# A front that multiplies the first half of the depth early, and two modulation units summed by TensorE in the attention

**Profile.** One profiled execution on the slowest core, in us unless ns is written; L12 is line 12 of the kernel. 1 busy time (PEld: TensorE's weight loads), 2 busy tenths in 40 slices (PEclk: granted clock), 3 DMA queues, 4 the chain that ended last, 5 costly groups with the idle time before them and its releaser, 6 DMA issues.

```text
span 1604.7 us, 17550 instructions
## 1 busy us (share of the span) xinstructions
PE 1498.1 (93%) x7059; PEld 1237.3 (77%) x7060; DVE 1330.3 (83%) x1206; ACT 991.6 (62%) x893; POOL 48.0 (3%) x46
## 2 busy tenths in 40 slices
PE   2897999998988879999999999999999999999995
PEld 2676778887767767888888888888888888888884
DVE  6885698775887779889889898888888888988996
ACT  2544443334565437777777777777777777777772
POOL 0000030000300003000000000000000000000000
PEclk9999999999999989999999999999999999999998
DMA  9882578884468238999999999999999999999990
GB/s 344 296 317 93 190 245 315 307 287 164 170 209 287 62 133 324 356 359 382 377 349 351 369 353 356 366 355 349 365 357 349 360 365 341 361 364 346 363 365 30
DMA packets 163163, 482.65 MB, mean 301 GB/s; under 512 B 8844, under 2 KB 10988, under 8 KB 163076
## 3 DMA queue, kind: packets, MB, share of 16 engines
q1 hardware_dynamic: 160612, 477.23, 81.2%
q10 hardware_dynamic: 2464, 4.23, 0.8%
HBM read 480.38 MB, written 1.05 MB: 300 GB/s over the span
## 4 chain that ended last, share of the span: by engine, by line
PE 55%; DVE 6%; issue 1%; ACT 1%; DVEq 0%; ACTq 0%
PE bank L1044 17%; PE bank L1046 17%; PE bank L1045 17%; DVE w_lo L1654 4%; PE bank L1117 1%; ACT w_hi L622 1%; PE bank L1441 1%; PE bank L1447 0%; DVE tok L2233 0%; PE bank L1448 0%; DVE hf_lo L1922 0%; DVE stat L1765 0%; DVE y_t L1758 0%; DVE y_t L1745 0%; DVE arena L2171 0%
## 5 line engine op out<-in xcount | busy, mean ns | idle before, releaser
L1654 DVE TENSOR_TENSOR w_lo<-raw,w_hi 128x2048 fp32r<-128x2048 f32 x405 | 931.7, 2328 | 110.7 <-ACT w_hi L622 87.1
L622 ACT ACTIVATE w_hi<-raw 128x2048 fp32r<-128x2048 f32 x336 | 639.6, 1918 | 164.8 <-PE bank L1046 164.8
L1044 PE MATMUL bank<-w_hi,l_hi 128*128 128x512 f32 (+1 forms) x1376 | 547.4, 398 | 29.4 <-DVE w_lo L1654 17.3
L1046 PE MATMUL bank<-w_hi,l_lo 128*128 128x512 f32 (+1 forms) x1376 | 537.5, 391 | 0.0
L1045 PE MATMUL bank<-w_lo,l_hi 128*128 128x512 f32 (+1 forms) x1376 | 537.1, 390 | 0.0
L1044 PEld LDWEIGHTS bank<-w_hi,l_hi 128*128 128x128 f32 x1376 | 261.6, 190 | 86.4 <-issue 24.8
L1046 PEld LDWEIGHTS bank<-w_hi,l_lo 128*128 128x128 f32 x1376 | 261.2, 190 | 55.3
L1045 PEld LDWEIGHTS bank<-w_lo,l_hi 128*128 128x128 f32 x1376 | 261.9, 190 | 51.4 <-issue 0.2
L1044 PE MATMUL bank<-w_hi,hf_hi 128*128 128x512 f32 x528 | 208.6, 395 | 3.6 <-DVE hf_lo L1922 3.0
L1046 PE MATMUL bank<-w_hi,hf_lo 128*128 128x512 f32 x528 | 206.6, 391 | 0.0
L1045 PE MATMUL bank<-w_lo,hf_hi 128*128 128x512 f32 x528 | 206.3, 391 | 0.0
(11 more groups left out here) (256 smaller groups left out, 795.4 us busy)
## 6 DMA issues: line engine op xcount, KB each, us to landing
raw<-in_moe_w_gate SPq DMA_DIRECT2D x112, 1024.0 KB, 7.3
raw<-in_moe_w_up SPq DMA_DIRECT2D x112, 1024.0 KB, 7.3
raw<-in_moe_w_down SPq DMA_DIRECT2D x112, 1024.0 KB, 7.3
raw<-in_ada_w SPq DMA_DIRECT2D x48, 1024.0 KB, 6.1
raw<-in_rec_w_in SPq DMA_DIRECT2D x16, 1024.0 KB, 5.5
raw<-in_attn_w_in SPq DMA_DIRECT2D x12, 1024.0 KB, 5.6
raw<-in_ffn_w_gate SPq DMA_DIRECT2D x11, 1024.0 KB, 5.1
raw<-in_ffn_w_up SPq DMA_DIRECT2D x11, 1024.0 KB, 5.4
```

Of the source, the lines that this page charges most:

```text
L622: act.activation(w_hi[:, m % SPLITS, :], raw[:, raw_i % SLOTS, :], ACT.Copy).then_inc(hi_ready, 1)
L1044: pe.matmul(dst, hi, w_hi_k, start=start, stop=False)
L1046: return pe.matmul(dst, lo, w_hi_k, start=False, stop=stop)
L1654: dve.tensor_tensor(w_lo[:, m % SPLITS, 0:n], raw[:, raw_i % SLOTS, 0:n], w_hi[:, m % SPLITS, 0:n].bitcast(F32), ALU.subtract).then_inc(ra ...
```

**Old kernel.**

| what | value |
|---|---|
| time, median of 3 (lowest to highest) | 1602.72 us (1602.39 to 1607.63) |
| the profiled execution: time, span | 1606.75 us, 1604.7 us |
| busy over the span | PE 93%, DVE 83%, ACT 62%, POOL 3% |
| first 20 us | PE 4.78, DVE 10.13, ACT 1.46 us busy, DMA 301 GB/s |
| 20 to 40 us | PE 6.62, DVE 14.47, ACT 6.48, 387 GB/s |
| 40 to 60 us | PE 12.49, DVE 15.45, ACT 11.22, 294 GB/s |
| 60 to 100 us | PE 40.00, DVE 34.26, ACT 17.40, 298 and 366 GB/s |
| 100 to 120 us | PE 16.94, DVE 19.58, ACT 8.50, 267 GB/s |
| 120 to 140 us | PE 17.59, DVE 8.52, ACT 8.04, 192 GB/s |
| 140 to 160 us | PE 14.31, DVE 11.63, ACT 10.85, 2 GB/s |
| 320 to 1604 us | PE 1233.31, DVE 1088.91, ACT 861.06, 310 GB/s |

**Reference program.**

```python
mods = jnp.einsum('bd,ldm->lbm', jax.nn.silu(c), ada_w) + ada_b[:, None, :]
for i in range(DEPTH):
    shift_m, scale_m, gate_m, shift_f, scale_f, gate_f = jnp.split(mods[i][:, None, :], 6, axis=-1)
    u = x * (1.0 + scale_m) + shift_m
    y = moba_mixer(u, positions, attn_w_in[j], attn_w_out[j])      # layer 0: q, k, v = split(u @ w_in, 3)
    x = layer_norm(ALPHA * x + (1.0 + gate_m) * y, ln_g[i, 0], ln_b[i, 0])
    u = x * (1.0 + scale_f) + shift_f
    ...                                                            # swiglu; then layer 1: hgrn2, mixture of 8 experts
```

**Patch.** The order of the front's parts is written out (`FRONT`): ada 0 and 2 (the first halves of shift and scale) come first, and the first depth halves of qkv 0, 1 and 2 are multiplied with the first half of the modulated `x`, while ada 1 and 3 are summed; the second depth halves follow. `x` is loaded in two transfers behind the fourth and fifth part. Qkv 0 and 1 accumulate in the four `Y_B` banks, qkv 2 in the pair. Ada 8 and 9 are no longer summed by VectorE: inside the first eight steps of the attention TensorE takes one column block each, as eight accumulating matmuls with the raw weights as stationary operand. The calls of ScalarE behind qkv 4 and 5 are as before: `splits.ahead(("qkv", 4))` (to the high half of wo 0's first part) before the four q banks are emptied, `splits.ahead(("qkv", 5), 2)` (to wo 0's second part) before the two v banks, `splits.ahead(("qkv", 5))` (to wo 1's first part) before the four k banks.

```diff
-    s = [("ada", j) for j in range(4)]
-    s += [("qkv", 0), ("qkv", 1), ("ada", 4), ("qkv", 2), ("ada", 5), ("qkv", 3), ("ada", 6),
-          ("qkv", 4), ("ada", 7), ("qkv", 5), ("ada", 8), ("ada", 9), ("wo", 0), ("wo", 1)]
+FRONT = [(("ada", 0), 0), (("ada", 0), 1), (("ada", 2), 0), (("ada", 2), 1),
+         (("qkv", 0), 0), (("ada", 1), 0), (("qkv", 1), 0), (("ada", 1), 1),
+         (("qkv", 2), 0), (("ada", 3), 0), (("ada", 3), 1), (("qkv", 0), 1), (("qkv", 1), 1), (("qkv", 2), 1),
+         (("ada", 4), 0), (("qkv", 3), 0), (("ada", 4), 1), (("qkv", 3), 1),
+         (("ada", 5), 0), (("qkv", 4), 0), (("ada", 5), 1), (("qkv", 4), 1),
+         (("ada", 6), 0), (("qkv", 5), 0), (("ada", 6), 1), (("qkv", 5), 1),
+         (("ada", 7), 0), (("ada", 7), 1), (("wo", 0), 0),
+         (("ada", 8), 0), (("ada", 8), 1), (("ada", 9), 0), (("ada", 9), 1),
+         (("wo", 0), 1), (("wo", 1), 0), (("wo", 1), 1)]
+X_BEHIND = {(("ada", 2), 1): 0, (("qkv", 0), 0): 1}
+ADA_ON_PE = (8, 9)
...
# TensorE
+            def ada_column(a, j):
+
+                if j == 0:
+                    pe.wait_ge(ada_cols_read, a)
+                    for h in range(2):
+                        i = RAW_AT[("ada", a), h]
+                        pe.wait_ge(raw_filled[i % SLOTS], 16 * (i // SLOTS + 1))
+                for kk in range(KD):
+                    w = raw[:, RAW_AT[("ada", a), kk // 4] % SLOTS, kk % 4 * W + j * P:kk % 4 * W + (j + 1) * P]
+                    ins = pe.matmul(SMALL_B[:, j:j + 1], w, ccol[:, kk:kk + 1], start=(kk == 0), stop=(kk == KD - 1))
+                if j == 3:
+                    ins.then_inc(ada_cols_full, 1)
...
-            for u in range(5):
-                project_qkv(u)
-                if u >= 1:
-                    add_partitions(3 + u)
+            for u in range(2):
+                for t in range(NT):
+                    half_product(Y_B[2 * u + t], ("qkv", u), t, 0)
+            add_partitions(1)
+            k_banks = []
+            for t in range(NT):
+                k_banks.append(claim())
+                half_product(k_banks[t], ("qkv", 2), t, 0)
+                if t == 0:
+                    add_partitions(3)
+            turn_rest_of_x(1)
+            for u in range(2):
+                for t in range(NT):
+                    half_product(Y_B[2 * u + t], ("qkv", u), t, 1).then_inc(qk_full, 1)
+            for t in range(NT):
+                half_product(k_banks[t], ("qkv", 2), t, 1).then_inc(pair_full, 1)
+            project_qkv(3)
+            add_partitions(4)
+            project_qkv(4)
+            add_partitions(5)
...
             turn_heads(0)
             project_qkv(5)
-            add_partitions(8)
+            add_partitions(6)
             turn_heads(D)
-            add_partitions(9)
+            add_partitions(7)
             gate_row_product(0)
...
+                if i < 4 * len(ADA_ON_PE):
+                    ada_column(ADA_ON_PE[i // 4], i % 4)
                 if 2 <= i <= NH + 1:
...
# VectorE, behind the rotary
+            ada_part(6, 0)
+            low(5, 0)
+            ada_read(5)
+            ada_part(6, 1)
+            low(5, 1)
             make_diag(0)
-            splits.ahead(("qkv", 5), 1)
-            ada_read(9)
-            fold(0, 0, 3)
+            ada_part(7, 0)
+            ada_read(6)
+            ada_part(7, 1)
+            low(0, 0, "wo")
+            ada_read(7)
...
+                if i in (3, NH):
+                    ada_read(ADA_ON_PE[i // NH])
+
+            fold(0, 0, 3)
```

More of the change, by code:

```diff
@@ L69, in plan_stream @@
 def plan_stream():
-    s = [("ada", j) for j in range(4)]
-    s += [("qkv", 0), ("qkv", 1), ("ada", 4), ("qkv", 2), ("ada", 5), ("qkv", 3), ("ada", 6),
-          ("qkv", 4), ("ada", 7), ("qkv", 5), ("ada", 8), ("ada", 9), ("wo", 0), ("wo", 1)]
+    s = []
     for g in range(len(FGROUPS)):
@@ L90, in parts_of @@
     return 1 if unit[0] in ("gate", "up", "down") and unit[1] == len(FGROUPS) - 1 else 2
-RAW = [(u, h) for u in plan_stream() for h in range(parts_of(u))]
+FRONT = [(("ada", 0), 0), (("ada", 0), 1), (("ada", 2), 0), (("ada", 2), 1),
[8 more added lines that the diff above has]
+X_BEHIND = {(("ada", 2), 1): 0, (("qkv", 0), 0): 1}
+ADA_ORDER = [0, 2, 1, 3] + list(range(4, DEPTH * ADA_UNITS))
+ADA_ON_PE = (8, 9)
+RAW = FRONT + [(u, h) for u in plan_stream() for h in range(parts_of(u))]
 for h in range(2):
@@ L278, in trunk_kernel @@
         hf_hi_ready = sem("hf_hi_ready")
-        x_loaded = sem("x_loaded")
+        x_loaded = [sem(f"x_loaded{t}") for t in range(NT)]
         smalls_loaded = sem("smalls_loaded")
@@ L296, in trunk_kernel @@
         pair_free = sem("pair_free")
+        xturn_full = sem("xturn_full")
+        xturn_read = sem("xturn_read")
+        qk_full = sem("qk_full")
+        qk_read = sem("qk_read")
         rotated = sem("rotated")
@@ L392, in trunk_kernel @@
         PAIR_AT, n = {}, 0
-        for stage, count in (("mod0", 4), ("qk", 8), ("v0", 2), ("turn_q", 4), ("v1", 2), ("turn_k", 4),
+        for stage, count in (("mod0", 2), ("qk", 4), ("v0", 2), ("turn_q", 4), ("v1", 2), ("turn_k", 4),
                              ("gate_row0", 2), ("scores", NH), ("gate_row1", 2), ("rec", 16), ("turn_ks", 4), ("intra", NH), ("turn_o", 4), ("gate_row2", 2),
@@ L421, in used @@
             if kind == "qkv":
-                first = {4: PAIR_AT["v0"], 5: PAIR_AT["v1"]}.get(a, PAIR_AT["qk"] + NT * a)
+                if a < 2:
+                    return qk_full, NT * (a + 1)
+                first = {4: PAIR_AT["v0"], 5: PAIR_AT["v1"]}.get(a, PAIR_AT["qk"] + NT * (a - 2))
                 return pair_full, first + NT
@@ L463, in ahead, with upto @@
             def ahead(self, unit, more=3):
-                last_part = SPLIT_AT[unit, parts_of(unit) - 1] + more
+                self.upto(SPLIT_AT[unit, parts_of(unit) - 1] + more)
+            def upto(self, last_part):
                 while self.next <= last_part:
@@ L512, in _ @@
                 sp.dma_start(dst, src).then_inc(raw_filled[i % SLOTS], 16)
-                if i == 1:
-                    sp.dma_start(x_t[:], x[0].rearrange("(t p) d -> p t d", p=P)).then_inc(x_loaded, 16)
+                if (unit, h) in X_BEHIND:
+                    t = X_BEHIND[unit, h]
+                    sp.dma_start(x_t[:, t, :], x[0, t * P:(t + 1) * P, :]).then_inc(x_loaded[t], 16)
             def expert_weights(p):
@@ L595, in _ @@
             whole_x(0, x_t, early_rows, [(gate_full, NT)] * NT)
-            whole_x(1, x_t, early_rows, [(pair_full, rec_at(3) + 1)] * NT)
+            whole_x(1, x_t, early_rows, [(zturn_full, zturn(2, NT - 1, 1))] * NT)
             pool.wait_ge(gcum_ready, 1)
@@ L699, in deviation, with modulate_x @@
                 act.activation(stat[:, t, 14:15], stat[:, t, 13:14], ACT.Sqrt).then_inc(std_ready, 1)
-            splits.ahead(("qkv", 0), 0)
-            act.wait_ge(ada_cols_read, 4)
+            def modulate_x(t, half):
+                if half == 0:
+                    b, read = pair_take(), pair_free
+                else:
+                    act.wait_ge(xturn_full, t + 1)
+                    b, read = TURN_B, xturn_read
+                ks, ts = slice(4 * half, 4 * half + 4), slice(t * P, (t + 1) * P)
+                for j in range(4):
+                    k = 4 * half + j
+                    ins = act.activation(big_a[:, k, ts], b[:, j * P:(j + 1) * P], ACT.Identity,
+                                         scale=modc[:, 0, KD + k:KD + k + 1], bias=modc[:, 0, k:k + 1])
+                ins.then_inc(read, 1)
+                act.wait_ge(read, t + 1)
+                act.activation(l_hi[:, ks, ts], big_a[:, ks, ts], ACT.Copy).then_inc(l_hi_ready, 1)
+            splits.upto(SPLIT_AT[("qkv", 0), 0])
+            act.wait_ge(ada_cols_read, 2)
             for t in range(NT):
[L705 to L708, removed]
+                modulate_x(t, 0)
+            splits.upto(SPLIT_AT[("qkv", 2), 0])
             act.wait_ge(angles_ready, 1)
@@ L714, in _ @@
             act.activation(lbc[:, 3:5, :], lbc[:, 0:2, :], ACT.Exp).then_inc(lb_exp_ready, 1)
-            for u in range(4):
+            splits.upto(SPLIT_AT[("qkv", 0), 1])
+            act.wait_ge(ada_cols_read, 4)
+            for t in range(NT):
+                modulate_x(t, 1)
+            for u in range(2):
+                splits.ahead(("qkv", u), 2)
+                for t in range(NT):
+                    act.wait_ge(qk_full, NT * u + t + 1)
+                    act.activation(tok[:, t, u * W:(u + 1) * W], Y_B[2 * u + t][:], ACT.Copy).then_inc(qk_read, 1)
+            for u in range(2, 4):
                 splits.ahead(("qkv", u), 2)
@@ L1077, in half_product @@
                 if unit in LEFTS:
-                    pe.wait_ge(l_lo_ready, 4 * LEFTS.index(unit) + (2 * h + t if unit == ("rwo", 0) else 2 * t + h) + 1)
+                    by_half = unit in (("qkv", 0), ("rwo", 0))
```

(85 more changed lines are left out.)

**Predicted.** The front was taken to wait for the ada sums, with VectorE pacing the qkv stretch. 1602.7 - 16 (earlier front) + 11 (wait behind qkv 5) + 12 (attention columns) = 1610 us, range 1599 to 1619.

**Effect.** New time over old: 1.0153, so slower.

The changed kernel takes 1626.51 us (median of 4 runs, 1619.09 to 1638.44) against 1604.49 us for the kernel before beside it (1602.39 to 1607.63): a ratio of 1.0153, 95% interval 1.012 to 1.0185. The two medians lie 22 us apart; the median of 25 more runs of the kernel before, made beside the experiments, is 1602.67 us, and against it the change is 24 us slower. Its four executions have spans of 1617.1, 1620.0, 1628.6 and 1636.3 us at mean granted clocks of 0.973, 0.971, 0.966 and 0.961: the longer one takes, the lower TensorE's clock was. The profile is of the execution with 1628.6 us (time 1630.75 us).

What follows compares the result with a forecast made beforehand.

Steps and rivals of the forecast that it cites:

- The earlier front: Front: first qkv matmul near 31 us instead of 48.6, qkv 5 ending near 112 us instead of 128.3, 16 us earlier.
- The wait behind qkv 5: Between qkv 5 and the scores: wo 0's second part waits for a raw buffer; about 18 us instead of 7.2.
- upper bound: Load of wo 0's second part behind qkv 5: about 5 us, at most 6.1 us.
- The attention, 12 us more: Attention: eight column blocks of 1.9 us, 15.2 us, less some 3 us of existing waits; about 12 us added.
- the wait of 0.51: Attention before the change: of a step's 2.58 us TensorE waits only 0.51, which column work can fill.
- The way to the other side: Front and attention: wo parts don't hold ScalarE up, more column work hidden; 1596 us; faster by over 0.3% given 0.18.

**Why the prediction was right and wrong.**

The forecast was 1610 us, slower for two reasons: a wait behind qkv 5 and extra work of TensorE in the attention. The direction and both places were right; the time was 1626.5 us, outside the range that ended at 1619. The main cause of the measured outcome is the ada columns summed by TensorE in the attention: with seven of the eight matmuls of each column block left out and nothing else changed, the kernel took 1605.1 us instead of 1626.5, so 21 of the 24 us are theirs. A good part of their price is a clock that stays low or falls: with all of them kept, but each streaming 128 columns instead of one (wide columns in what follows), the changed kernel took 1618.0 us (8.5 less), and a kernel whose wait behind qkv 5 had been shortened took 1606.0 us instead of 1619.6 (13.5 less). The step of the forecast that failed most is therefore the attention's: it added 12 us, at full clock, and 21.5 came.

- **The earlier front, 16 us at the end of qkv 5: too much.** The first product came 16.7 us earlier (31.96 instead of 48.62 us), but the end of qkv 5 only 10.4 (117.88 instead of 128.33). The step that failed was that the whole gain would last through the qkv units; for waits of TensorE among them the forecast put nothing. Of the 6.3 us lost there, 3.9 are such waits (0.53, 0.72 and 2.65 us). The longest comes about so: VectorE works in order, and its read of ada 4 stands ahead of qkv 4's last low half, behind sums that TensorE makes after qkv 3. VectorE waited 5.41 us for that, TensorE then 2.65 us, and in the profiled execution it went on at half clock, which it did in one of the five other traces of this front. In those five the end of qkv 5 lies at 116.6 to 118.3 us, so that this front brings 10 to 12 us there.
- **The wait behind qkv 5, 18 us instead of 7.2: right in mechanism, 22.4 us in fact.** The chain (read of ada 6, ada 7's second part, buffer free, load, split, v banks) stands in the trace link by link; the load took 5.2 us, as forecast, though the 6.1 us that the forecast took for its upper bound is a median. Moving one read of VectorE behind that part cut the 22.4 us to 11.7. On the time the wait cost 7.0 us with single columns (not clear of the noise), 8.7 with one column matmul of eight, and 12.0 with wide columns. The 4 us too few are the work behind the idling at half clock, at which the forecast did not price it: the turning of the k heads (two groups of eight), a sum and the gate row's product took 9.4 us together after TensorE had idled 10.89, where before they took 5.2. With the read moved TensorE waited only 1.15 and 1.63 us there, and still the gate row's product ran at half clock (3.63 us, before 1.96); in a run with wide columns and the same 1.63 us ahead of that work the clock stayed full (1.96 us).
- **The attention, 12 us more: this step failed, and twice.** It priced a column block at full clock, 1.9 us, from four-matmul sums that ran between dense products. In the attention the first four blocks took 3.4 to 3.5 us, and everything around them ran at half speed, too: granted clock 0.50 from 130 to 160 us, 6.94 us a step, 47.7 us in all instead of 26.2. At full clock the term would have been too large: a step takes 3.60 us there, 1.0 more than the 2.58 before and not 1.9, since from its own start to the next work's a block takes 1.71 us, the wait of 0.51 is gone, and the rest of the step takes 1.89 us in place of 2.07. With the clock held full by wide columns the attention took 32.8 us, 6.6 more than before, about half of the 12 that the forecast added.
- **The way to the other side** asked for the front's gain whole, no hold-up of ScalarE and hidden columns. With the read moved and seven eighths of the column matmuls left out, the kernel took 1596.4 us, 6 us faster than before, so that is about what the new front alone can bring. That the forecast gave 1596 us for this way is luck: it had the front's 16 us whole and the column work hidden, while in this kernel the end of qkv 5 came 11.5 us earlier and the column work was left out. With the read moved and all the columns kept it was 1619.6 us, and 1606.0 with wide ones.

Put together from the medians: -6 us for the front, +10 for the columns at full clock (1606.0 - 1596.4), +13.5 for the clock they bring down (1619.6 - 1606.0), +7 for the longer wait (1626.5 - 1619.6): 24 us. These are steps from one kernel to the next, so they add up by construction, and the shares hang on the order: by way of the kernels that kept the wait they are -6 us for the front, +9 for the wait (1605.1 - 1596.4), +13 for the columns (1618.0 - 1605.1) and +8.5 for the clock (1626.5 - 1618.0).

The Trainium skill, "TensorE: Matmul & The Clock Gate", "What's actually happening", says that a throttled clock is the default, that activity lifts it, and that the gate goes by how busy the engine has been. The trace agrees on the two levels: the stretches of the attention have a granted clock of 0.50 or 1.00, or something between where it changed. On "busy" it has to be read with care: counted as busy for 10.00 of 10 us, TensorE had 0.50 with single-column matmuls (140 to 150 us of the kernel with the shortened wait) and 1.00 with the same matmuls at 128 columns.

What stays open is why a clock that had fallen came back near 166 us in the change and near 157 us in the kernel with the shorter wait, while column blocks were still running. No run was made for it. It also stays open whether the 128 moving columns keep the clock up or the 128 columns that each of these matmuls then writes, since both changed together.

**What to carry to other kernels.**

Moving sums from VectorE to TensorE as matmuls of one column is not priced by their time in a warm stretch: look at the granted clock where they will stand. Streaming the same column 128 times is worth a try there: here it cost 0.1 us a block and kept the clock. Before a wait is blamed on the last engine named, follow the ring of buffers: here a read of four columns, placed one line too early in VectorE's order, held up a load, a split, two PSUM banks and TensorE. And a path shortened at its start is worth only what the waits behind it leave: 16.7 us at the first product became 10.4 at the last.

**What the runs showed of the hardware.**

- TensorE's clock fell to half while the profile shows no idle time of the engine from the first score on: in the changed kernel with one read of VectorE moved back it went from 1.90 us for a column block (130.75 and 133.41 us) to 2.98 and then 3.41 (142.58 us).
- A float32 matmul of 128x128 weights with 1 moving column and one with 128 take about the same: 1.84 and 1.95 us for 16 passes at full clock.
- The granted clock reads 1.00 for the whole stretch from 40 to 60 us in the kernel before, though its matmuls of 512 columns, 0.63 us each, started every 0.43 us until 54.3 us, and every 0.23 us after it: at the start of an execution the spacing tells the clock, not the record.
- The kernels whose attention ran largely at half clock spread most: the change 19 us (4 runs), the one with the read moved back 21 us (10 runs). Those with wide columns spread by 8 us (4 and 10 runs), those with one column matmul of eight by 7 and 12 (10 runs each), the kernel before by 12 (25 runs).
